# The second table's gathers issued further behind the first table's

## The diff under test

The place at which GpSimd issues the second table's row n comes from a table built ahead of the kernel. The first 8 rows keep their places 29 to 36. Row n from 8 on goes to place n + 36 plus the smallest of three numbers: 6, (n - 48) // 8 but not under 0, and (287 - n) // 8. So the extra distance grows by one for each eight rows from row 56 on, is 6 from row 96 to row 239, and falls again by one for each eight rows, to 0 for the last eight. In the window of falling distance two rows may go to one place. The order in which TensorE uses the rows, the rings and every wait's count are as they were.

```diff
+def v_steps():
+
+    at = {}
+    for n in range(PAIRS):
+        step = EARLY_AT + n if n < EARLY else n + LAG + min(V_BEHIND, max(0, (n - 48) // 8), (PAIRS - 1 - n) // 8)
+        at.setdefault(step, []).append(n)
+    return at
+
+
+EARLY, EARLY_AT, V_BEHIND = 8, 29, 6
+V_AT = v_steps()
...
-        EARLY, EARLY_AT = 8, 29
...
                 if n == EARLY_AT:
                     pool.wait_ge(*filled("q", 1, 1))
-                if EARLY_AT <= n < EARLY_AT + EARLY:
-                    gather_v(*divmod(n - EARLY_AT, UK))
-                if LAG + EARLY <= n < LAG + PAIRS:
-                    gather_v(*divmod(n - LAG, UK))
+                for m in V_AT.get(n, []):
+                    gather_v(*divmod(m, UK))
```

## What the kernel has to compute

```python
def block(args):                       # 128 tokens at a time, 4 blocks
    xb, idb, gb = args                 # idb: 128 tokens x 128 expert numbers
    u_sel = u_tab[idb].astype(jnp.float32)
    act = jax.nn.gelu(jnp.einsum('tkd,td->tk', u_sel, xb.astype(jnp.float32)), approximate=False)
    return jnp.einsum('tk,tkd->td', gb * act, v_tab[idb].astype(jnp.float32))
```

## Where the time went without the edit

| what | value |
| --- | --- |
| median of 3 runs | 1795.7 us (1791.59 to 1798.59) |
| the profiled execution's own time | 1782.63 us |
| its span | 1780.9 us |
| PE busy | 1393.4 us (78%) |
| DVE busy | 1045.7 us (59%) |
| POOL busy | 775.6 us (44%) |
| gathers, `q0 software_dynamic` | 536.92 MB, 76.8% of 16 DMA engines |
| `u` gathers (L697), first and last start | 248.6 to 1146.0 us |
| `v` gathers (L709), first and last start | 306.2 to 1270.8 us |

### Its profile

How to read it: one execution, slowest core, us unless ns; L and a number is a source line. 1 busy time by engine, 2 the same in 40 slices (tenths; PEclk the granted TensorE clock), 3 DMA queues, 4 the chain that set the end, 5 groups by cost and what they waited for, 6 DMA issues and landing times.

```text
span 1780.9 us, 17811 instructions
## 1 busy us (share of the span) xinstructions
PE 1393.4 (78%) x5996; PEld 819.7 (46%) x5996; DVE 1045.7 (59%) x2838; ACT 347.4 (20%) x784; POOL 775.6 (44%) x847
## 2 busy tenths in 40 slices
PE   7999989568668978686667668768887787877877
PEld 6899567545445655464322546112233332333333
DVE  3624269365755587777764636454465666666653
ACT  3321331011323231101100001010122212222221
POOL 3000015345556556556655465665434243333331
PEclk9999899779879889768877789779989899999899
DMA  3222728679989999899999898999999999999995
GB/s 144 72 95 108 283 86 281 228 279 411 379 335 349 342 406 380 313 333 374 411 402 410 324 344 312 364 417 417 417 421 422 421 422 422 421 422 421 422 421 235
DMA packets 130315, 599.48 MB, mean 337 GB/s; under 512 B 15920, under 2 KB 15920, under 8 KB 97456
## 3 DMA queue, kind: packets, MB, share of 16 engines
q0 software_dynamic: 115776, 536.92, 76.8%
q1 hardware_dynamic: 14256, 61.15, 9.0%
q10 hardware_dynamic: 192, 0.26, 0.0%
HBM read 596.18 MB, written 2.10 MB: 336 GB/s over the span
## 4 chain that ended last, share of the span: by engine, by line
PE 37%; DMA 27%; issue 11%; DVE 10%; another core or an unknown queue 6%; ACT 4%; POOL 4%; DVEq 1%; ACTq 0%; SPq 0%; POOLq 0%
DMA arena<-in_peer_uv,arena 18%; DMA arena<-in_peer_v,arena 7%; PE psum L1014 7%; PE psum L1070 7%; PE psum L1051 5%; PE psum L775 4%; DVE arena L1759 4%; PE psum L773 3%; POOL arena L709 2%; DMA arena<-in_peer_u,arena 2%; PE psum L995 1%; POOL arena L697 1%; PE psum L815 1%; PE psum L1022 1%
## 5 line engine op out<-in xcount | busy, mean ns | idle before, releaser
L1759 DVE CUSTOM_DVE_ANT_0 arena<-arena,psum 128x1024 f32<-128x1024 f32 x512 | 621.4, 1215 | 383.7 <-DMA arena<-in_peer_uv,arena 218.0
L1070 PE MATMUL psum<-arena 128*128 128x512 f32 x896 | 433.5, 641 | 96.7 <-ACT arena L1333 96.7
L697 POOL DMA_INDIRECT arena<-in_peer_u,arena x288 | 272.3, 945 | 399.3 <-PE psum L838 231.0
L709 POOL DMA_INDIRECT arena<-in_peer_v,arena x288 | 272.8, 947 | 234.7 <-PE psum L1051 105.3
L729 POOL DMA_INDIRECT arena<-in_peer_uv,arena x220 | 206.1, 937 | 324.5 <-PE psum L1070 283.2
L1070 PEld LDWEIGHTS psum<-arena 128*128 128x128 f32 x896 | 178.8, 205 | 355.2 <-issue 220.7
L1051 PE MATMUL psum<-arena 128*32 128x512 f32 x1152 | 248.7, 737 | 88.9 <-DMA arena<-in_peer_v,arena 60.4
L1014 PE MATMUL psum<-arena 128*128 128x128 f32 x1024 | 132.8, 288 | 45.2 <-issue 44.0
L1051 PEld LDWEIGHTS psum<-arena 128*32 128x32 f32 x1152 | 44.4, 123 | 242.0 <-issue 128.4
L1014 PEld LDWEIGHTS psum<-arena 128*128 128x128 f32 x1024 | 126.8, 202 | 55.2 <-issue 55.0
L1333 ACT ACTIVATE arena<-arena 128x128 f32<-128x128 f32 x224 | 71.5, 390 | 307.7 <-DVE arena L1745 273.5
(11 more groups left out here) (243 smaller groups left out, 1406.8 us busy)
## 6 DMA issues: line engine op xcount, KB each, us to landing
arena<-in_w_in SPq DMA_DIRECT2D x28, 1024.0 KB, 4.8
arena<-in_w_out SPq DMA_DIRECT2D x16, 512.0 KB
arena<-in_peer_w_q SPq DMA_DIRECT2D x16, 512.0 KB
arena<-in_peer_w_q SPq DMA_DIRECT2D x8, 1024.0 KB
arena<-in_peer_u,arena POOLq DMA_INDIRECT x292, 6.1
arena<-in_peer_v,arena POOLq DMA_INDIRECT x292, 21.5
arena<-in_peer_uv,arena POOLq DMA_INDIRECT x220, 28.0
arena<-in_x SPq DMA_DIRECT2D x4, 512.0 KB, 5.1
```

Of the source, the lines that this page charges most:

```text
L697: pool.indirect_dma_start(row, None, u_d, bass.IndirectOffsetOnAxis(ap=eid[i % 2][:, c:c + 1], axis=0)).then_inc(landed, 16)
L709: pool.indirect_dma_start(row, None, v_d, bass.IndirectOffsetOnAxis(ap=eidT[k % (2 * PH // UH)][:, at_:at_ + 1], axis=0)).then_inc(landed, 16)
L1070: mm = pe.matmul(bank[y_bank[i][half]], diag_w[q % 2][:, j], row[:, D + half * 512:D + (half + 1) * 512], start=False, stop=c == SEL - 1, ...
L1759: dve.tensor_tensor_reduce(row, row, h2p[i], 1.0, 0.0, ALU.mult, ALU.add, dots[:, c:c + 1]).then_inc(s["u_free"], 1)
```

## Expected

The supply of gathered rows was taken to bound the kernel where the change acts; half of 27 us of unused DMA time, 13 us, off 1795.7 us gave 1783 us, with a range of 1760 to 1812 us.

## Timing with the edit

New time over old: 1.0291, so slower.

The changed kernel is slower: 1843.22 us median (1839.59 to 1851.28) against 1792.47 us (1781.52 to 1798.59) for the kernel before in the same comparison, a ratio of 1.0291 with a 95% interval of 1.0265 to 1.0316. Two more executions, the profiled one at 1840.11 us and one at 1862.34 us, are not among the nine behind this median. The profiled span is 1838.4 us. In the changed kernel L709 gathers a row of the first table, L721 one of the second, L741 one of 8 KB; L1061 is TensorE's sum over rows of the second table and L1769 VectorE's dot product.

A forecast was written before the change was run, and what follows sets the result against it.

The forecast's parts named there:

- The waits to be removed: From 440 to 1270 us: VectorE waits 93.6 us for first-table rows, GpSimd 93.4 us before second-table gathers for TensorE's buffers.
- that idle DMA time would be filled, 13 us of 27: Three projection, attention and DeltaNet stretches: unused DMA time of about 7, 8 and 12 us, 27 together; half won, 13 us.
- The strongest way to the other side: DeltaNet and attention steps: second-table rows land late, VectorE stops, DMA engines drain; about 1815 us; slower overall given 0.26.

## Review

### Why the prediction was wrong

The prediction was 1783 us, 13 us faster; the kernel takes 1843 us, 2.9% more than before.

**The waits to be removed were read rightly, and they shrank.** It said that GpSimd stands in front of second-table gathers until TensorE frees a buffer, and that this holds up the first table. With the change GpSimd's wait for TensorE went from 93.4 to 45.8 us and VectorE's for the first table from 93.6 to 39.8 us.

**The step that failed: that idle DMA time would be filled, 13 us of 27.** It counted what the later issue frees and gave the rows' shorter lead no price in the sum. In DeltaNet's places (a place is one turn of the loop over the gathered rows; DeltaNet's steps stand at places 143 to 199) the DMA share fell from 0.95 to 0.81 over the same work, and that stretch alone grew from 179.9 to 213.9 us. That is 34.0 of the 57.5 us by which the two profiled executions differ at their last dot product. The projections and attention ahead of it took 13 us more, but so did one execution in which nothing was changed there, so these are not shown.

**The main cause** is that a second-table row is issued too few places ahead of its use, where TensorE and VectorE work in turns: TensorE takes four rows at once, and the fourth is now issued two places ahead instead of eight (the first five instead of eleven). GpSimd issues such a row behind a first-table gather which waits for VectorE to be two places short of the use. At a DeltaNet step VectorE waits for TensorE, TensorE waits for the row, and the row has not been issued since GpSimd waits for VectorE. In DeltaNet's places TensorE waited for 20 of the 57 rows, 17 of them the third or fourth of their four, and went on 6.5 us after such a row's issue (median); before, it waited for none. TensorE's 14 groups of four rows there, rows 108 to 163, took 105.0 us from first to last matmul instead of 37.3, and between 866 and 875 us, while GpSimd stood still in such a turn, the DMA share was 0.29. From 440 us to the last second-table rows GpSimd's wait for VectorE in front of first-table gathers went from 28.4 to 141.6 us and TensorE's wait for second-table rows at its weight loads from 95.8 to 174.5 us. The experiments show it: when TensorE took the rows later by the same number of places, with every gather issued as in the changed kernel, the loss fell from 2.91% to 0.46% (0.01 to 0.91). With only the 57 rows of the DeltaNet steps six places late the kernel was 2.08% slower (1.49 to 2.67), and with as many rows of the query projections, where VectorE mostly goes its own way, 0.68% (0.32 to 1.05).

The Trainium skill says in "DMA: Bandwidth & Descriptors", section "Anatomy of one DMA — SWDGE (gpsimd) path", that DMA engines do not wait on semaphores and that any such wait happens on the issuing sequencer before dispatch. The trace agrees in that the wait stands on GpSimd and holds what is behind it: after 13.90 us of waiting for VectorE in front of a first-table gather, the second-table gather behind it went out with 0.30 us of idle time before it, so it had nothing of its own to wait for.

**The strongest way to the other side was the right one, and too small.** The prediction described this loop in words, with leads of eight and two places, and priced it at six microseconds in each of three stretches and more near 900 us, 1815 us in all. The DeltaNet stretch alone cost 34 us. What should have warned is the pace against the landing: DeltaNet's 56 places took 179.9 us before, 3.2 us a place, and the first-table gathers whose landing the page of the kernel before resolves took 6.1 us (median). By these two figures (an estimate) two places are 6.4 us, and a lead that just equals the landing leaves nothing for the wait of the gather ahead in GpSimd's order.

**Two rows of the profile that mislead here.** The total of a wait (95.8 us of TensorE waiting for the second table before the change) was taken as a sign of how bad it already was. Such a total says little: with TensorE taking the rows later it was 157.8 us at the weight loads, and the kernel was 0.5% off the one before. With the rows of the query projections late it grew by 38 us in their places and VectorE's idle time by 8 us; with the rows of DeltaNet late it grew by 51 us in theirs and VectorE's idle time by 28 us. What counts is whether VectorE, and by it GpSimd, stands behind that wait. And the page of the kernel before has 21.5 us from issue to landing for the second table, which would call even the old lead of eight places, some 26 us, a narrow one. That median is of the kernel's last four gathers alone, issued from 1741 us on. In DeltaNet's places the rows that TensorE waited for in the changed kernel took 6.5 us, and before, with eight places, none of the 57 was waited for.

**What stays open** is how much of the loss lies in the attention and projection steps ahead of DeltaNet; with only the rows up to row 167 late they took 338.3 us, more than any of the four executions that have nothing, or only the last five places, changed there (316.0 to 330.6 us). The loss goes with distance more smoothly than a threshold would (1.48% at three places, 2.91% at six), and at three places TensorE waited for only 5 of the 57 rows. Rows late only up to row 167 cost 1.73% and only from row 176 on 0.36%, together 0.8% less than all of them; that the delay in one stage makes the other's dearer is possible, but no run tells it from the spread between executions. The last 0.46% with TensorE's use moved along is not explained.

### What to carry to other kernels

When one engine issues two streams of loads in a fixed order, moving one stream back takes its buffers' pressure off the other, and it takes the same number of steps from its own lead: compare the lead, in microseconds, with the time from issue to landing before moving it. Take that time from gathers of the same stage, and see how many gathers stand behind a median. Look then for steps at which the two consumers wait for each other. There a late load is not absorbed; it goes round through the issuing engine, and the transfers run dry. Moving the use later by as much took most of the loss away here, but won nothing over the kernel before (ratio 1.0046).

### What the runs showed of the hardware that was not expected

TensorE's matmuls on the second table's rows show a higher busy time while they wait: the same 1152 of them cover 298.2 us in the changed kernel against 248.7 us before, though the mean of one grew only from 737 to 758 ns. So a higher busy time of TensorE over the whole span (1419.6 against 1393.4 us, with 5996 matmuls in both) was no sign of more work here.
